# Order of neighbouring TensorE products over the strips of the array, and an inverse with its halves exchanged

## The edit

The order of products is changed so that neighbours lie in different strips (rows or columns) of the array: the small products of the LoRA weights, the S5 inputs and outputs (the two groups of a pair alternate), the chunk products, the level scores and the products with the values. In the inverse, w(12), the transposed inverse, is kept with its two halves of partitions exchanged, so that the four products of one chunk index in banks 4 and 5 lie in the four quarters of the array; for that the first step makes 16 more products (bank 6) that move w(14) to the other half, VectorE adds the identity to bank 6 instead of w(14), and the chunk's right-hand side in bank 3 is written to exchanged halves too. The last S5 outputs in chunks 0 and 1 stand as two and two instead of one, two and one.

```diff
@@ -714,6 +715,7 @@
             pe.wait_ge(consts, 1)
 
             AR = w(0, 2).rearrange("p (m r t) -> p m r t", m=NM, r=2)
+            halves = (slice(0, 64), slice(64, 128))
 
             for _ in range(10):
                 mm(ps[7][:, 0:P], ones[:, :], ones[:, :], start=True, stop=True)
@@ -766,7 +768,6 @@
                     wa, g2 = sc("wa2"), sc("g2")
                     for b in range(NB):
                         mm(ps[2][:, b * SEQ:(b + 1) * SEQ], wa[0:64, b * P:(b + 1) * P], pads["wag"][0:64, 0, 1:SEQ + 1], start=True, stop=True)
-                    for b in range(NB):
                         mm(ps[3][:, b * SEQ:(b + 1) * SEQ], wa[64:128, b * P:(b + 1) * P], pads["wag"][64:128, 0, 1:SEQ + 1], start=True, stop=True)
                     for b in range(NB):
                         i = mm(ps[4][:, b * SEQ:(b + 1) * SEQ], g2[:, b * P:(b + 1) * P], pads["wag"][:, 1, 1:SEQ + 1], start=True, stop=True)
@@ -813,8 +814,8 @@
 
                 if q:
                     pe.wait_ge(s5_rot, q)
-                for jj in range(2):
-                    for k in range(2):
+                for k in range(2):
+                    for jj in range(2):
                         j = 2 * q + jj
                         r = slice(32 * (j % 4), 32 * (j % 4) + 32)
                         i = mm(ps[6 + jj][:, k * SEQ:(k + 1) * SEQ], bt_s5[r, k, j // 4, :],
@@ -822,7 +823,7 @@
                 i.then_inc(s5_bu, 1)
 
             def s5_output(q, n):
-                jj, k = n // 4, n % 4
+                jj, k = n % 2, n // 2
                 j = 2 * q + jj
                 o = ps[2][32 * (j % 4):32 * (j % 4) + 32, (j // 4) * SEQ:(j // 4 + 1) * SEQ]
                 zc, zs = s5_cos[q % 2][:, jj], s5_in[q % 2][:, jj]
@@ -855,24 +856,45 @@
                 i.then_inc(nat_mm, 1)
 
 
-            def blocks(bank, lhs, rhs, done):
-
+            def block(bank, lhs, rhs, m, rows, cols):
+                t = slice(m * CH, (m + 1) * CH)
+                return mm(ps[bank][cols, t], lhs[rows, t], rhs[rows, t], start=True, stop=True)
+
+            turned = ((halves[0], halves[1]), (halves[1], halves[0]))
+
+            def inverse_start():
                 for m in range(NM):
-                    for h in range(2):
-                        r = slice(64 * h, 64 * h + 64)
-                        i = mm(ps[bank][r, m * CH:(m + 1) * CH], lhs[r, m * CH:(m + 1) * CH],
-                               ident64[r, :] if rhs is None else rhs[r, m * CH:(m + 1) * CH], start=True, stop=True)
-                i.then_inc(done, 1)
+                    t = slice(m * CH, (m + 1) * CH)
+                    for r, o in turned:
+                        mm(ps[3][r, t], w(14)[r, t], ident64[r, :], start=True, stop=True)
+                        i = mm(ps[6][o, t], ident64[r, :], w(14)[r, t], start=True, stop=True)
+                i.then_inc(lev_p, 1)
+
+            def inverse_product():
+                for m in range(NM):
+                    for r, o in turned:
+                        i = block(3, w(14), w(11), m, r, o)
+                i.then_inc(lev_p, 1)
+
+            def inverse_sums(both):
+                for m in range(NM):
+                    for r, o in turned:
+                        if both:
+                            straight = block(4, w(12), w(13), m, o, r)
+                        i = block(5, w(13), w(12), m, o, o)
+                if both:
+                    straight.then_inc(lev_x, 1)
+                i.then_inc(lev_x, 1)
 
             pe.wait_ge(lev_m, 1)
             pe.wait_ge(nat_kept, 1)
-            blocks(3, w(14), None, lev_p)
+            inverse_start()
             project_part(7, 0, 1)
 
             for l in range(1, LEVELS):
                 pe.wait_ge(lev_m, l + 1)
                 pe.wait_ge(lev_xk, 2 * l)
-                blocks(3, w(14), w(11), lev_p)
+                inverse_product()
                 if l == 1:
                     pe.wait_ge(lr_gates, 4)
                     s5_inputs(0)
@@ -884,9 +906,7 @@
                     project_part(6 + l, 0, 0)
                 pe.wait_ge(lev_pk, l)
                 pe.wait_ge(nat_kept, 3)
-                if l < LEVELS - 1:
-                    blocks(4, w(12), w(13), lev_x)
-                blocks(5, w(13), w(12), lev_x)
+                inverse_sums(l < LEVELS - 1)
                 if l == 1:
                     project(7, 1)
                 elif l < LEVELS - 1:
@@ -900,49 +920,48 @@
                     pe.wait_ge(ch_sk, 2 * c)
                 for b in range(NB):
                     m = b * NCH + c
-                    for h in range(2):
-                        r = slice(64 * h, 64 * h + 64)
-                        o = ps[3][r, b * CH:(b + 1) * CH]
-                        i = mm(o, w(8)[r, m * CH:(m + 1) * CH], w(4)[r, m * CH:(m + 1) * CH], start=True, stop=c == 0)
-                        if c >= 1:
-                            i = mm(o, AR[r, m, 0, :], state[r, c % 2, b, :], start=False, stop=True)
+                    o = ps[3][:, b * CH:(b + 1) * CH]
+                    for r, t in turned:
+                        i = mm(o[t], w(8)[r, m * CH:(m + 1) * CH], w(4)[r, m * CH:(m + 1) * CH], start=True, stop=c == 0)
+                    if c >= 1:
+                        for r, t in turned:
+                            i = mm(o[t], AR[r, m, 0, :], state[r, c % 2, b, :], start=False, stop=True)
                 i.then_inc(ch_rhs, 1)
                 if c < 2:
                     s5_output(3, 4 * c)
+                    s5_output(3, 4 * c + 1)
                 pe.wait_ge(ch_rhsk, c + 1)
                 for b in range(NB):
                     m = b * NCH + c
-                    for h in range(2):
-                        r = slice(64 * h, 64 * h + 64)
-                        i = mm(ps[4][r, b * CH:(b + 1) * CH], w(12)[r, m * CH:(m + 1) * CH], rhs_t[r, b, :], start=True, stop=True)
+                    for r, t in turned:
+                        i = mm(ps[4][r, b * CH:(b + 1) * CH], w(12)[t, m * CH:(m + 1) * CH], rhs_t[t, b, :], start=True, stop=True)
                 i.then_inc(ch_u, 1)
                 if c < 2:
-                    s5_output(3, 4 * c + 1)
                     s5_output(3, 4 * c + 2)
+                    s5_output(3, 4 * c + 3)
                 pe.wait_ge(ch_uk, c + 1)
                 if c < NCH - 1:
                     for b in range(NB):
                         m = b * NCH + c
-                        for h in range(2):
-                            r = slice(64 * h, 64 * h + 64)
-                            o = ps[5][r, b * CH:(b + 1) * CH]
-                            mm(o, w(5)[r, m * CH:(m + 1) * CH], u_t[r, b, :], start=True, stop=False)
-                            i = mm(o, w(6)[r, m * CH:(m + 1) * CH], w(4)[r, m * CH:(m + 1) * CH], start=False, stop=True)
+                        o = ps[5][:, b * CH:(b + 1) * CH]
+                        for r in halves:
+                            mm(o[r], w(5)[r, m * CH:(m + 1) * CH], u_t[r, b, :], start=True, stop=False)
+                        for r in halves:
+                            i = mm(o[r], w(6)[r, m * CH:(m + 1) * CH], w(4)[r, m * CH:(m + 1) * CH], start=False, stop=True)
                     i.then_inc(ch_s, 1)
                 for b in range(NB):
                     m = b * NCH + c
-                    for h in range(2):
-                        r = slice(64 * h, 64 * h + 64)
-                        if (c, m, h) == (0, 0, 0):
-                            pe.wait_ge(proj_kept, 11)
-                        o = ps[0][r, m * CH:(m + 1) * CH]
-                        mm(o, u_t[r, b, :], w(9)[r, m * CH:(m + 1) * CH], start=True, stop=False)
-                        i = mm(o, w(4)[r, m * CH:(m + 1) * CH], w(10)[r, m * CH:(m + 1) * CH], start=False, stop=c == 0)
-                        if c >= 1:
-                            i = mm(o, state[r, c % 2, b, :], AR[r, m, 1, :], start=False, stop=True)
+                    if (c, b) == (0, 0):
+                        pe.wait_ge(proj_kept, 11)
+                    o = ps[0][:, m * CH:(m + 1) * CH]
+                    for r in halves:
+                        mm(o[r], u_t[r, b, :], w(9)[r, m * CH:(m + 1) * CH], start=True, stop=False)
+                    for r in halves:
+                        i = mm(o[r], w(4)[r, m * CH:(m + 1) * CH], w(10)[r, m * CH:(m + 1) * CH], start=False, stop=c == 0)
+                    if c >= 1:
+                        for r in halves:
+                            i = mm(o[r], state[r, c % 2, b, :], AR[r, m, 1, :], start=False, stop=True)
                 i.then_inc(ch_y, 1)
-                if c < 2:
-                    s5_output(3, 4 * c + 3)
 
             def s5_glu_half(k):
 
@@ -964,22 +983,20 @@
             def level_scores(li):
                 L = HG_LEVELS[li]
                 pe.wait_ge(hg_scaled, li + 1)
-                for hd in range(4):
-                    e, b = hd % 2, hd // 2
-                    r = slice(64 * e, 64 * e + 64)
-                    t = w3(LEVEL_SCALED[li])[r, b, :]
```

(39 more changed lines are left out.)

## What the kernel has to compute

```python
def step(S, inp):                       # RWKV-7, per head (4 heads of 64), 256 steps
    r_t, w_t, k_t, v_t, kk_t, b_t = inp
    sa = jnp.einsum('bhvk,bhk->bhv', S, -kk_t)
    S = (S * w_t[:, :, None, :] + sa[..., None] * b_t[:, :, None, :]
         + v_t[..., None] * k_t[:, :, None, :])
    return S, jnp.einsum('bhvk,bhk->bhv', S, r_t)
# S5 mixer: a complex diagonal state space, its output
y = jnp.einsum('tbgp,gcp->btgc', x_re, c_re) - jnp.einsum('tbgp,gcp->btgc', x_im, c_im)
# mixture of experts, for each of the 32 experts
he = jax.nn.silu(xt @ w_gate[e]) * (xt @ w_up[e])
y = y + combine[:, e:e + 1] * (he @ w_down[e])
```

## The kernel as it stood

| what | value |
|---|---|
| median of three runs | 659.99 us (659.09 to 660.80) |
| profiled execution: time, span | 659.61 us, 657.9 us |
| mean granted TensorE clock | 0.952 |
| busy over the span: PE, PEld, DVE, ACT | 539.6, 279.6, 222.6, 122.9 us |
| 50 to 100 us: PE, DVE busy; granted clock | 48.55, 45.04 us; 1.00 |
| 100 to 150 us: PE, DVE busy; granted clock | 47.24, 42.01 us; 1.00 |
| 150 to 200 us: PE, DVE busy; granted clock | 47.79, 38.38 us; 1.00 |
| share of the DMA engines: 150 to 200 us, 200 to 250 us, 350 us to the end | 0.23, 1.01, 0.96 |

### Its profile

One profiled execution on the slowest core, in us unless ns is written; L12 is line 12 of the kernel. 1 busy time (PEld: TensorE's weight loads), 2 busy tenths in 40 slices (PEclk: granted clock), 3 DMA queues, 4 the chain that ended last, 5 costly groups with the idle time before them and its releaser, 6 DMA issues.

```text
span 657.9 us, 10179 instructions
## 1 busy us (share of the span) xinstructions
PE 539.6 (82%) x4312; PEld 279.6 (42%) x4312; DVE 222.6 (34%) x430; ACT 122.9 (19%) x255; POOL 22.6 (3%) x66
## 2 busy tenths in 40 slices
PE   6999999989998999577687687978758768477984
PEld 5888787755456444124124132342412314124221
DVE  7899799878867301001001010010100100001013
ACT  3224531126224121101001001020100201001033
POOL 2042000000010000000000000000000000000000
PEclk9999999999999999889798798998979979989898
DMA  8983030383119999999999999999999999999992
GB/s 308 422 333 130 3 130 15 148 306 144 65 42 381 398 426 428 427 429 428 427 428 423 428 427 427 427 429 426 427 430 425 425 427 428 426 430 421 419 376 100
DMA packets 24940, 222.78 MB, mean 339 GB/s; under 512 B 3904, under 2 KB 3904, under 8 KB 11200
## 3 DMA queue, kind: packets, MB, share of 16 engines
q1 hardware_dynamic: 24896, 222.13, 81.4%
HBM read 221.07 MB, written 1.05 MB: 338 GB/s over the span
## 4 chain that ended last, share of the span: by engine, by line
PE 46%; DMA 42%; DVE 7%; ACT 2%; issue 1%; SPq 1%; DVEq 0%; ACTq 0%
DMA spread<-in_w_down 41%; PE banks L1162 13%; PE banks L731 10%; PE banks L958 4%; PE banks L1166 3%; PE banks L863 2%; PE banks L830 1%; DMA spread<-in_xT 1%; PE banks L1100 1%; PE banks L1121 1%; PE banks L1129 1%; PE banks L1231 1%; PE banks L1179 1%; SPq L492 1%; PE banks L1108 1%
## 5 line engine op out<-in xcount | busy, mean ns | idle before, releaser
L1162 PE MATMUL banks<-ring,spread 128*32 128x512 f32 (+1 forms) x1152 | 139.4, 639 | 63.2 <-issue 46.1
L1162 PEld LDWEIGHTS banks<-ring,spread 128*32 128x32 f32 x1152 | 38.4, 117 | 163.0 <-issue 163.0
L1162 PE MATMUL banks<-spread 128*32 (+1 forms) x576 | 72.1, 659 | 27.5 <-DMA spread<-in_w_down 26.8
L2050 DVE TENSOR_TENSOR spread<-col,spread 128x256 f32<-128x256 f32 x22 | 9.3, 421 | 240.2 <-PE banks L1162 216.7
L731 PE MATMUL banks<-spread,ring 128*128 128x256 f32 x320 | 72.0, 382 | 0.0
L731 PEld LDWEIGHTS banks<-spread,ring 128*128 128x128 f32 x320 | 60.1, 190 | 11.0 <-issue 3.2
L1162 PEld LDWEIGHTS banks<-spread 128*32 128x32 f32 x576 | 20.3, 119 | 73.3 <-issue 73.3
L2101 DVE TENSOR_TENSOR spread<-banks,spread 128x512 f32<-128x512 f32 x11 | 11.6, 1054 | 112.2 <-PE banks L1162 100.0
L1505 ACT ACTIVATE spread<-banks,col 128x128 f32<-128x128 f32 x80 | 22.9, 368 | 140.3 <-PE banks L1100 140.3
L1100 PEld LDWEIGHTS banks<-spread 128*128 128x128 f32 x320 | 36.5, 192 | 8.4 <-issue 8.4
L1100 PE MATMUL banks<-spread 128*128 128x128 f32 x320 | 38.4, 278 | 0.0
(11 more groups left out here) (404 smaller groups left out, 533.1 us busy)
## 6 DMA issues: line engine op xcount, KB each, us to landing
ring<-in_w_up SPq DMA_DIRECT2D x29, 2048.0 KB, 27.5
spread<-in_w_down SPq DMA_DIRECT2D x28, 2048.0 KB, 28.0
ring<-in_w_gate SPq DMA_DIRECT2D x26, 2048.0 KB, 27.3
ring<-in_w_in SPq DMA_DIRECT2D x10, 1024.0 KB, 18.8
ring<-in_w_gate SPq DMA_DIRECT2D x12, 512.0 KB, 10.3
ring<-in_w_gate SPq DMA_DIRECT2D x6, 1024.0 KB, 27.2
spread<-in_w_down SPq DMA_DIRECT2D x12, 512.0 KB, 11.7
spread<-in_w_out SPq DMA_DIRECT2D x1, 3072.0 KB, 10.6
```

The lines of the kernel that those rows point to most:

```text
L1162: m_ = mm(out_bank[rows, :], lhs[:, c, rows], wt, start=c == 0, stop=c == last, tile_position=(0, TILE * k))
L2050: return tt(dst.rearrange("p b (x s) -> p b x s", x=4), iota32.unsqueeze(1).unsqueeze(1).broadcast_to([P, TB, 4, TILE]), rt[:, 128:224].re ...
```

## A guess before measuring

The prediction took TensorE and VectorE work up to the routing as the bound, with savings there reaching the end whole. Its terms, 2.2 + 1.3 + 0.8 + 1.1 - 0.3 = 5.1 us, gave 655 us, range 651.5 to 658.8.

## On the chip

New time over old: 0.9967, so close to no change.

The changed kernel took 657.75 us in the median of nine runs (657.01 to 658.67), the kernel before 659.99 us (659.09 to 660.92). The ratio is 0.9967, with a 95% interval of 0.9958 to 0.9977: faster by 2.2 us, less than half of what was forecast.

What follows compares the result with a forecast made beforehand.

Steps and rivals of the forecast that it cites:

- the level loop: From 79 to 121 us: VectorE runs without a gap except waits of 2.01 and 0.24 us, so at most about 2.2 us won.
- the chunk loop: Last S5 outputs as two pieces a chunk, 1.3 us, and alternating accumulating pairs, 0.8 us over four chunks: 2.1 us shorter.
- the stretch of the level scores: TensorE-bound stretch: level scores, 0.2 us four times, and the product with the values save about 1.1 us.
- a doubled first product: In the inverse: the doubled first product may give back 0.3 us.
- 42 ns: Level loop: time per inverse product over four quarters, instead of 64 ns, saving 0.7 us in each of four levels.
- the cap: Level loop: VectorE's waits for TensorE limit the gain to about 2.2 us, however much is taken from TensorE.
- the last S5 outputs in pairs: Chunk loop: two pieces a chunk instead of three save about 1 us in each of two chunks, 1.3 us after VectorE's copies.
- alternating accumulating products: Chunk loop: accumulating pairs that now alternate give perhaps 0.8 us over four chunks.
- The loop's term: Chunk loop: the forecast saving of 2.1 us, 1.3 from paired last S5 outputs and 0.8 from alternating accumulating products.
- The way to a slower kernel: Inverse: products in exchanged halves don't overlap, 107 ns each, VectorE waits in each level; about 663 us, chance of slower 0.04.

## Review

### Why the forecast had the right direction and twice the size

The forecast was 655.0 us, 5.1 us less than before: 2.2 from the level loop, 2.1 from the chunk loop, 1.1 from the stretch of the level scores, less 0.3 for a doubled first product. Measured were 2.2 us less (657.75 against 659.99 us).

**The main cause of the measured gain** is that VectorE, the limit of the level loop, lost its only waits for TensorE: 2.01 and 0.24 us at 118 to 121 us. The loop went from 55.10 to 52.78 us. The forecast had said that the change could win at most these waits, about 2.2 us, however much it took from TensorE. This step was right: TensorE saved 0.95 us in each of four levels (32 products in 1.09 instead of 2.04 us, 34 instead of 64 ns each) and 0.9 us in each S5 output group, over 6 us in all, and only 2.3 us of that arrived. With the S5 outputs alone in pairs VectorE's waits were 0.25 and 0.24 us and the level loop 53.29 us; with everything in the new order but those S5 outputs, it was 52.79 us. The Trainium skill, TensorEngine Tiling (Array Packing), Tiling Modes, counts a 64x64 tiling as four independent tiles; 34 ns a product over four quarters against 64 over two agrees with it. The forecast had taken 42 ns, too careful, but beyond the cap it didn't matter.

**The step that failed is the chunk loop.** It was forecast 2.1 us shorter (1.3 from the last S5 outputs in pairs, 0.8 from alternating accumulating products) and became 0.46 us longer (15.43 to 15.89 us). The forecast priced it with rows at a clock of 1.00 and didn't ask what the won time would be turned into. Of the time that TensorE won and VectorE's pace didn't let through, a wait of 4.67 us was made directly ahead of the loop, and the granted clock was 0.50, 1.2 of 2.4 GHz, from 130.0 us, at the end of that wait, until about 136.9 us. A pair of S5 output pieces then took 1.00 us instead of 0.56. With the wait filled by 20 products of ones that nobody reads, the clock stayed at 1.00, the loop took 13.98 us, and the kernel 655.59 us, so neither the new order nor the exchanged halves cost the time. The halved clock costs 1.9 us in the loop (15.89 - 13.98). The same shows in the kernel before with only the level loop's S5 outputs in pairs: the level loop won 1.81 us, the chunk loop lost 1.55 us behind a wait of 1.47 us and at the halved clock, and the kernel took 659.56 us. The Trainium skill, TensorE: Matmul & The Clock Gate, Part 1, says that the throttled clock is the default state and that activity releases it, with levels of 1.2 and 2.4 GHz; the trace agrees, 0.50 behind the wait and 1.00 once TensorE had worked for a time.

**The loop's term was also too big at the full clock:** 1.45 us instead of 2.1, shown by the kernel before with only the loop's order changed (15.43 to 13.98 us, wait 0.86 us, clock 1.00, 658.64 us in all). In that kernel the chain of waits goes over to VectorE's copies and scans from 134.25 to 138.63 us, so what TensorE saves in that stretch isn't on the path; in the kernel before, TensorE's S5 output pieces stood on it (137.96 and 138.89 us).

**The stretch of the level scores gave 0.48 us instead of 1.1.** Three level scores on the chain went from 0.67 to 0.62 us and a fourth from 0.66 to 0.61, not down by 0.2 each: the products of the three already alternated between column strips, at 42 ns each, and are at 39 ns now. The product with the values went from 1.73 to 1.46 us (starts 181.51 to 183.24 before, 179.29 to 180.75 after).

**The doubled first product of the inverse cost nothing visible.** VectorE's wait for it was 1.08 us before and 1.11 after; 0.3 us had been set aside.

**The way to a slower kernel did not come.** It was that products with rows and columns in exchanged halves don't overlap, so that the inverse's 16 products in bank 3 take 107 ns each. They take 1.08 us together (121.83 to 122.91 us), 67 ns each, as in straight halves before (127.44 to 128.52 us).

Put together: 2.32 - 0.46 + 0.48 = 2.34 us to the first gather, and the medians differ by 2.24 us. What the granted clock does in a wait of 1.5 to 2.3 us I can't forecast from these runs: two such waits, in two other orders of the products, were each followed by 3.4 us at the halved clock, which began at different distances from the wait, while a wait of 0.86 us was not.

### What to carry to other kernels

Before pricing a saving on an engine, ask where the time goes that the next engine's pace doesn't let through: here TensorE's surplus became one long wait just ahead of a chain of short dependent products, and these then ran at half clock. Look for the granted clock behind every wait that a change lengthens; here, filling the wait with products that nobody reads was worth about as much as the whole change (from 657.75 to 655.59 us, where the change had won 2.24 us). An order over four quarters of the array paid most where neighbours used two (64 to 34 ns a product), and little where column strips alternated already (42 to 39 ns).

### What the hardware did that I had not expected

Waits of TensorE ahead of the chunk loop, and the granted clock in the loop, in profiled executions:

| kernel | wait, us | clock below 1, at | chunk loop, us |
|---|---|---|---|
| before | 0.86 | none | 15.43 (old order) |
| before, only the chunk loop's order new | 0.86 | none | 13.98 |
| changed, wait filled with 20 products | filled | none | 13.98 |
| before, only the S5 outputs of the level loop in pairs | 1.47 | 130.3 to 133.8 | 16.98 (old order) |
| changed, those S5 outputs put back | 2.26 | 131.2 to 134.6 | 15.04 |
| changed | 4.67 | 130.0 to 136.9 | 15.89 |

A wait as short as 1.47 us was followed by the halved clock. In the changed kernel the clock fell while TensorE still waited (130.0 us, work from 130.82 us). After the waits of 1.47 and 2.26 us it fell when TensorE had already been at work again for 0.4 and 0.9 us. These are single executions, one for each kernel.
